# Compression blocks laid out by the projection, and the position added as they leave the turning bank

## The edit

`rawT` gets another layout: (kind, token pair in a block, group, block), written so by the projection, each token pair in the two places that overlapping blocks read. The position is added as the data leaves the turning bank: eight `tensor_tensor` of 64 x 128 elements for a tile stand for two copies of 64 x 512. The positions are loaded first thing and turned and copied in the constants. The compression has no bias products, no wait for their result, and an operand whose blocks lie side by side.

```diff
@@ -134,8 +134,7 @@
 
         self.w_in = [M.sb(f"w_in{i}", [P, KT, c1 - c0])[:] for i, (c0, c1) in enumerate(PROJ[:WHOLE])]
         for (c0, c1), room in zip(PROJ[WHOLE:], later):
-            flat = room[:].rearrange("p j s -> p (j s)")[:, 0:KT * (c1 - c0)]
-            self.w_in.append(flat.rearrange("p (k c) -> p k c", k=KT))
+            self.w_in.append(room[:, 0:KT * (c1 - c0)].rearrange("p (k c) -> p k c", k=KT))
         self.x_t = M.sb("x_t", [P, D])
         self.posp, self.freq = M.sb("posp", [P, NT + 1]), M.sb("freq", [P, NF])
         self.w_loaded, self.x_loaded = [M.sem(f"p_w{i}") for i in range(4)], M.sem("p_x")
@@ -146,6 +145,7 @@
         self.cmp_w1 = self.w_in[1].rearrange("p k c -> p (k c)").rearrange("p (c lp h) -> p c lp h", c=2, lp=LP)
         self.cmp_w2 = self.w_in[0].rearrange("p k c -> p (k c)")[:, 0:2 * DH].rearrange("p (c d) -> p c d", c=2)
         self.cmp_pos = M.sb("cpos", [2 * LP, 2 * DH])
+        self.posT = M.sb("cposT", [P, 2, LP])
         self.cmp_loaded, self.pos_loaded = M.sem("cc_ld"), M.sem("cc_ldp")
 
     def load_products(self, sp):
@@ -198,6 +198,7 @@
 
             ends = a["positions"].rearrange("b (n s) -> (b n) s", s=CMP_STRIDE)[1:1 + N_CMP, CMP_STRIDE - 1:CMP_STRIDE]
             sp.dma_start(posc_i[:], ends, allow_slow_non_contiguous=True).then_inc(ld_posc, 16)
+            F.load_positions(sp)
             F.load_products(sp)
 
         @block.gpsimd
@@ -243,6 +244,8 @@
             pe.wait_ge(masks, 10)
             pe.wait_ge(ld_rows, 64)
             pe.wait_ge(own, 1)
+            pe.wait_ge(F.pos_loaded, 16)
+            nc.tensor.transpose(pS[:, 2, 0:CMP_BLOCK], F.cmp_pos[:], C["ident"][0:CMP_BLOCK, 0:CMP_BLOCK])
             nc.tensor.transpose(pS[:, 0, 0:19], rows[:], C["ident"][0:19, 0:19])
             nc.tensor.transpose(pS[:, 1, 0:NT], pos_r[:], C["ident"][0:NT, 0:NT]).then_inc(tr, 1)
 
@@ -258,6 +261,7 @@
             dve.wait_ge(tr, 1)
             S.mark(nc.vector.tensor_copy(C["vec"][:], pS[:, 0, 0:19]))
             S.mark(nc.vector.tensor_copy(posp[:, 0:NT], pS[:, 1, 0:NT]))
+            S.mark(nc.vector.tensor_copy(F.posT[:], pS[:, 2, 0:CMP_BLOCK].rearrange("p (c l) -> p c l", c=2)))
             dve.wait_ge(masks, 10)
             S.mark(nc.vector.tensor_copy(C["iota"][:], C["iota_i"][:]))
             S.mark(nc.vector.tensor_copy(C["iota_p"][:], C["iota_p_i"][:]))
@@ -343,7 +347,6 @@
             sp.wait_ge(xs_ready, 1)
             sp.dma_start(x_t[:], x_rows[1]).then_inc(x_loaded, 16)
             F.load_weights(sp, range(WHOLE, 4))
-            F.load_positions(sp)
             with sp.Fori(2, NT) as t:
                 sp.wait_ge(xs_ready, t)
                 sp.dma_start(x_t[:], x_rows[bass.ds(t, 1)].rearrange("a p d -> (a p) d")).then_inc(x_loaded, 16)
@@ -596,8 +599,16 @@
             def late_y(t):
                 low_y(t, 2, y_odd)
                 dve.wait_ge(y_turned, 5 * t + 5)
-                nc.vector.tensor_copy(R["rawT"][0:DH, :, bass.ds(t * P + 1, P)], pY[0][0:DH])
-                nc.vector.tensor_copy(R["rawT"][DH:, :, bass.ds(t * P, P)], pY[0][DH:]).then_inc(y_even, 1)
+                for c in range(2):
+                    for q in range(2):
+                        for half in range(2):
+                            rows = slice(DH * half, DH * half + DH)
+                            of = pY[0][rows, 2 * c:2 * c + 2].rearrange("p g (j f two) -> p two f g j", f=8, two=2)
+                            pos = F.posT[rows, c, 8 * q:8 * q + 8].unsqueeze(2).unsqueeze(3).to_broadcast([DH, 8, 2, 8])
+                            last = nc.vector.tensor_tensor(
+                                R["rawT"][rows, c, 8 * q:8 * q + 8, :, bass.ds(t * 8 + 1 - q, 8)],
+                                of[:, half], pos, ALU.add)
+                last.then_inc(y_even, 1)
 
             def tile(t, S, last=False):
                 latents(t, S)
@@ -661,17 +672,14 @@
     LP = CMP_BLOCK // 2
     with ExitStack() as ctx:
         M = Mem(nc, ctx, C["sems"])
-        w1, w2, pos = F.cmp_w1, F.cmp_w2, F.cmp_pos
-        posT = M.sb("cposT", [P, 2, LP])
-        shift = M.sb("cshift", [P, 2])
+        w1, w2 = F.cmp_w1, F.cmp_w2
         sg, hid = M.sb("csg", [P, 2, G_NSA * N_CMP]), M.sb("chid", [P, 2, G_NSA * N_CMP])
         kc = M.sb("ckc", [64, G_NSA, DH])
         t1, t2 = M.sb("ct1", [64, G_NSA, 2, 8]), M.sb("ct2", [64, G_NSA, 2, 8])
         pH = [M.ps(f"cpH{i}", [P, 512]) for i in range(2)]
-        pB = [M.ps(f"cpB{i}", [P, 512]) for i in range(2)]
         pO, pT = M.ps("cpO", [64, 4, DH]), M.ps("cpT", [P, 4, P])
-        ld, ldp, turned, posT_ready = F.cmp_loaded, F.pos_loaded, M.sem("cc_turned"), M.sem("cc_posT")
-        shifted, hid_ready, sg_ready, silu = M.sem("cc_shift"), M.sem("cc_hid"), M.sem("cc_sg"), M.sem("cc_silu")
+        ld = F.cmp_loaded
+        hid_ready, sg_ready, silu = M.sem("cc_hid"), M.sem("cc_sg"), M.sem("cc_silu")
         out_ready, own, kc_ready, kc_turned = M.sem("cc_out"), M.sem("cc_own"), M.sem("cc_kc"), M.sem("cc_kct")
         zero, zero2 = M.sem("cc_zero"), M.sem("cc_zero2")
         block = ctx.enter_context(nc.Block())
@@ -686,17 +694,10 @@
         @block.vector
         def _(dve):
             S = Steps(own)
-            dve.wait_ge(turned, 1)
-            nc.vector.tensor_copy(posT[:], pT[:, 0, 0:2 * LP].rearrange("p (c l) -> p c l", c=2)
-                                  ).then_inc(posT_ready, 1)
-            dve.wait_ge(posT_ready, 1)
-            for c in range(2):
-                dve.wait_ge(hid_ready, 2 * c + 1)
-                nc.vector.tensor_copy(shift[:, c:c + 1], pB[c][:, 0:1]).then_inc(shifted, 1)
             for c in range(2):
                 dve.wait_ge(sg_ready, c + 1)
-                nc.vector.scalar_tensor_tensor(hid[:, c, :], pH[c][:, 0:G_NSA * N_CMP], shift[:, c:c + 1], sg[:, c, :],
-                                               ALU.add, ALU.mult).then_inc(silu, 1)
+                nc.vector.tensor_tensor(hid[:, c, :], pH[c][:, 0:G_NSA * N_CMP], sg[:, c, :], ALU.mult
+                                        ).then_inc(silu, 1)
             dve.wait_ge(zero2, 1)
             dve.wait_ge(out_ready, 1)
             S.mark(nc.vector.tensor_copy(kc[0:N_CMP], pO[0:N_CMP, 0:2, :]))
@@ -711,26 +712,16 @@
         @block.scalar
         def _(act):
             for c in range(2):
-                act.wait_ge(hid_ready, 2 * c + 2)
-                act.wait_ge(shifted, c + 1)
-                nc.scalar.activation(sg[:, c, :], pH[c][:, 0:G_NSA * N_CMP], ACT.Sigmoid, bias=shift[:, c:c + 1]
-                                     ).then_inc(sg_ready, 1)
+                act.wait_ge(hid_ready, c + 1)
+                nc.scalar.activation(sg[:, c, :], pH[c][:, 0:G_NSA * N_CMP], ACT.Sigmoid).then_inc(sg_ready, 1)
 
         @block.tensor
         def _(pe):
-            pe.wait_ge(ldp, 16)
-            nc.tensor.transpose(pT[:, 0, 0:2 * LP], pos[:], C["ident"][0:2 * LP, 0:2 * LP]).then_inc(turned, 1)
             pe.wait_ge(ld, 48)
-            pe.wait_ge(posT_ready, 1)
             for c in range(2):
                 for lp in range(LP):
-                    last = nc.tensor.matmul(pB[c][:, 0:1], w1[:, c, lp, :], posT[:, c, lp:lp + 1],
-                                            start=(lp == 0), stop=(lp == LP - 1))
-                last.then_inc(hid_ready, 1)
-                for lp in range(LP):
-                    c0 = 2 * lp + 1
-                    windows = R["rawT"][:, 2 * c:2 * c + 2, c0:c0 + CMP_STRIDE * (N_CMP - 1) + 1:CMP_STRIDE]
-                    last = nc.tensor.matmul(pH[c][:, 0:G_NSA * N_CMP], w1[:, c, lp, :], windows,
+                    last = nc.tensor.matmul(pH[c][:, 0:G_NSA * N_CMP], w1[:, c, lp, :],
+                                            R["rawT"][:, c, lp, :, 1:1 + N_CMP],
                                             start=(lp == 0), stop=(lp == LP - 1))
                 last.then_inc(hid_ready, 1)
             pe.wait_ge(silu, 2)
@@ -2265,8 +2256,9 @@
                 R["k_pe"] = M.sb("k_pe", [P, NT, ROPE])
                 with ExitStack() as blocks:
                     M = Mem(nc, blocks, C["sems"])
-                    R["rawT"] = M.sb("rawT", [P, 4, SEQ + 1])
-                    F = Ahead(nc, M, a, (R["latT"], R["rawT"]))
+                    R["rawT"] = M.sb("rawT", [P, 2, CMP_BLOCK // 2, G_NSA, N_CMP + 2])
+                    F = Ahead(nc, M, a, (R["latT"][:].rearrange("p j s -> p (j s)"),
+                                         R["rawT"][:].rearrange("p c l g n -> p (c l g n)")))
                     constants(nc, C, F, a)
                     project(nc, C, R, F, a)
                     compress(nc, C, R, F)
```

## What the kernel has to compute

```python
def compress(kv, pos_emb, w1, w2):          # kv: 1024 tokens x 2 groups x 64
    S = kv.shape[1]
    n_cmp = (S - CMP_BLOCK) // CMP_STRIDE + 1      # 63 blocks of 32, stride 16
    idx = jnp.arange(n_cmp)[:, None] * CMP_STRIDE + jnp.arange(CMP_BLOCK)[None, :]
    blocks = kv[:, idx] + pos_emb[:, None, :]
    hid = jax.nn.silu(jnp.einsum('bnlgd,ldh->bngh', blocks, w1))
    return hid @ w2
...
    kc = compress(k_c, cmp_pos[0], cmp_w1[0], cmp_w2[0])
    vc = compress(v_c, cmp_pos[1], cmp_w1[1], cmp_w2[1])
```

## The kernel as it stood

| | |
|---|---|
| measured, median of 3 (lowest to highest) | 2547.68 us (2545.14 to 2547.79) |
| the profiled execution: its time / its span | 2546.39 / 2544.5 us |
| PE busy | 2298.4 us (90%) |
| DVE busy | 1861.3 us (73%) |
| ACT busy | 1399.9 us (55%) |
| compression, first to last instruction | 216.9 to 246.3 us |

### Its profile

How to read it: one execution, slowest core, us unless ns; L and a number is a source line. 1 busy time by engine, 2 the same in 40 slices (tenths; PEclk the granted TensorE clock), 3 DMA queues, 4 the chain that set the end, 5 groups by cost and what they waited for, 6 DMA issues and landing times. The chain is left out here.

```text
span 2544.5 us, 39823 instructions
## 1 busy us (share of the span) xinstructions
PE 2298.4 (90%) x12759; PEld 1605.6 (63%) x12760; DVE 1861.3 (73%) x3380; ACT 1399.9 (55%) x1766; POOL 351.9 (14%) x254
## 2 busy tenths in 40 slices
PE   7997888888888957999999999999999999999993
PEld 5666555455555844677666667677667666667662
DVE  4342666677876666789887878899889887778883
ACT  4231444465654123576666656677667665556662
POOL 1110000000002211112112112121212112111211
PEclk9997999899998977999999999999999999999996
DMA  4001000000003524798878778889888877877974
GB/s 145 16 17 40 6 5 5 17 1 1 1 1 110 210 90 154 278 345 328 305 279 301 274 280 306 315 302 368 295 320 332 321 283 247 294 268 285 336 285 161
DMA packets 109750, 504.27 MB, mean 198 GB/s; under 512 B 12035, under 2 KB 21438, under 8 KB 75902
## 3 DMA queue, kind: packets, MB, share of 16 engines
q1 hardware_dynamic: 91358, 451.26, 46.1%
q0 software_dynamic: 16032, 43.92, 7.3%
q10 hardware_dynamic: 2304, 8.39, 0.8%
HBM read 467.22 MB, written 36.31 MB: 198 GB/s over the span
## 5 line engine op out<-in xcount | busy, mean ns | idle before, releaser
L1996 DVE TENSOR_TENSOR e_lo<-raw,e_hi 128x2048 fp32r<-128x2048 f32 x396 | 903.4, 2288 | 225.5 <-ACT e_hi L1917 224.3
L1917 ACT CAST e_hi<-raw 128x2048 fp32r<-128x2048 f32 x396 | 754.1, 1908 | 296.2 <-PE e_pU L1793 134.0
L1786 PE MATMUL e_pU<-e_hi,e_xhi 128*128 128x512 f32 x1056 | 313.3, 419 | 3.9 <-ACT e_hi L1917 3.8
L1786 PE MATMUL e_pU<-e_hi,e_xlo 128*128 128x512 f32 x1056 | 287.5, 394 | 0.0
L1793 PE MATMUL e_pU<-e_lo,e_xhi 128*128 128x512 f32 x1056 | 284.5, 391 | 0.0
L1786 PEld LDWEIGHTS e_pU<-e_hi,e_xhi 128*128 128x128 f32 x1056 | 186.0, 191 | 116.6 <-issue 65.0
L1786 PEld LDWEIGHTS e_pU<-e_hi,e_xlo 128*128 128x128 f32 x1056 | 201.3, 191 | 45.6
L1793 PEld LDWEIGHTS e_pU<-e_lo,e_xhi 128*128 128x128 f32 x1056 | 199.5, 189 | 43.1
L1729 POOL DMA_INDIRECT acc<-e_y,e_idx x33 | 62.6, 1897 | 916.7 <-ACT e_y L1940 916.7
L1786 PE MATMUL e_pD<-e_hi,e_hhi 128*128 128x512 f32 x528 | 159.4, 424 | 1.5 <-DVE e_hlo L2002 1.5
L1786 PE MATMUL e_pD<-e_hi,e_hlo 128*128 128x512 f32 x528 | 143.4, 393 | 0.0
(11 more groups left out here) (382 smaller groups left out, 3742.5 us busy)
## 6 DMA issues: line engine op xcount, KB each, us to landing
raw<-in_moe_w SPq DMA_DIRECT2D x396, 1024.0 KB, 7.8
x_t<-in_x SPq DMA_DIRECT2D x8, 512.0 KB, 3.4
raw<-in_w_out SPq DMA_DIRECT2D x8, 512.0 KB, 5.7
r_x<-in_x SPq DMA_DIRECT2D x8, 512.0 KB, 4.7
acc<-r_h ACTq DMA_DIRECT2D x8, 512.0 KB, 5.3
hn<-r_hn ACTq DMA_DIRECT2D x8, 512.0 KB, 4.5
f_h<-acc SPq DMA_DIRECT2D x8, 512.0 KB, 8.0
out<-f_o SPq DMA_DIRECT2D x8, 512.0 KB, 4.1
```

Source lines behind the costliest of these rows:

```text
L1786: last = T.matmul(bank(out, b), a[:, k, :], hi[sl][:, c0 + 512 * b:c0 + 512 * b + 512], start=first and a is a_hi and (k, c0) == steps[0], ...
L1917: nc.scalar.copy(hi[sl][:], raw[r][:]).then_inc(hi_ready, 1)
L1996: V.tensor_tensor(lo[sl][:], raw[r][:], hi[sl][:].bitcast(F32), ALU.subtract).then_inc(lo_ready, 1)
```

## Measured

Change in run time: -0.65%.

The changed kernel took 2529.72 us (median of 6, 2528.57 to 2534.51) against 2547.21 us (2545.12 to 2547.9) for the kernel before on the same chip: a ratio of 0.9935, 95% interval 0.9920 to 0.9951, so 12.5 to 20.4 us less. A later set on another occasion gave 2528.20 us and 0.9932 (0.9909 to 0.9955).

The account below looks back on a forecast made before the run. PE alone was taken to set the end of the compression stage. From 2547.7 us, minus 11.6 (bias passes and positions), minus 1.0 (windowed passes), plus 0.6 (adds, constants) gave 2535.7 us, range 2531.5 to 2540.5.

Parts of the forecast that it names:

- The direction: Whole kernel: faster at 0.93, within 0.2% at 0.04, slower at 0.03.
- the largest term: Compression: transposed positions and bias passes leave PE, 7.4 + 4.2 = 11.6 us less, all on the path.
- The bias products and the turn of the positions hold TensorE for 11.6 us, all on the path.: Compression: both go, 7.4 + 4.2 = 11.6 us, since the next stage starts only when this one has ended.
- With a contiguous operand the windowed passes gain 1 us, not 5, because the clock stays low for most of them.: Compression, 64 windowed passes: most at 0.22 us, some 18 at 0.14, so 12.5 to 14 us, gaining 1 us.
- its own counting: Compression: clock back about 10 us after the stage begins, some 18 passes at 0.14 us, the others at 0.22.
- The rest of the stage stays as it is.: Compression: the tail behind the products, 243 to 246 us, stays.
- The adds and the constants cost 0.6 us, and only the last tile shows the adds.: Projection's turning bank: eight adds for two copies, +0.4 us at the last tile; constants' transpose and copy, +0.2 us.
- All adds at 0.7 us each, 2569 us.: Projection: a tile takes 4.2 us more on DVE, PE waits in all eight, 2569 us; slower given 0.03.
- Behind the compression nothing changes.: Stages after the compression: no term in the sum; the next starts only when the compression has ended.

## Review

### Why the prediction missed

The direction and the largest term held, the size did not: 2535.7 us was forecast with a range of 2531.5 to 2540.5, and 2529.7 us was measured. The step that failed is what side-by-side columns give the 64 windowed passes: 1.0 us in the forecast, 5.3 us measured.

The main cause of the gain is that the 64 one-column bias passes, with the turn and copy of the positions ahead of them, no longer hold TensorE between the windowed ones: 11.4 us (216.96 to 224.37 and 231.37 to 235.40). With the bias side alone taken out of the kernel before, the stage behind the compression began 12.0 us earlier; with the whole change it began 15.0 us earlier. The other 3.0 us are what the new layout and the adds give net: against the run with the bias side alone taken out, the windowed passes take 8.8 us instead of 14.05, and they start 2.2 us later. That gain needs both parts of the change, because the one-column passes also keep TensorE's clock low for the passes behind them. With them put back into the changed kernel, the windowed passes took 12.4 us, so 3.6 us of their gain was gone, and the kernel took 2545.3 us, where it can't be told from the kernel before (ratio 0.9997, 0.9981 to 1.0013). With extra passes of 126 columns in the same places the clock rose after 4.9 us and stayed up, and all 128 passes took 16.9 us instead of 23.6. In the kernel before, the low clock by itself cost the windowed passes nothing: with their stride they took 14.2 us there, and 14.05 us in the run without the bias side, where the clock was at the upper level for all but the first 3 us.

Point by point:

- *The bias products and the turn of the positions hold TensorE for 11.6 us, all on the path.* Right. With the bias side alone taken out of the kernel before, the next stage began 12.0 us earlier, and was still 12.0 us ahead at the experts.
- *With a contiguous operand the windowed passes gain 1 us, not 5, because the clock stays low for most of them.* This is the step that failed. They gained 5.3 us, from 14.2 to 8.8. One half of its mechanism was right: the pass with stride takes the same time at either clock, and the contiguous one is faster only at the upper. With the stride put back alone the 64 passes took 14.03 us, and 14.05 us in the kernel before without its bias products, although there the clock was at the upper level for all but the first few us. The other half was not. The forecast let the clock stay low for 10 us after the stage begins, as in the profile before; it was low for 3 us. That long stretch belonged to the one-column products that the change removes, and the forecast carried it over to a kernel that no longer has them. By its own counting, 46 passes at 0.217 us and 18 at the measured 0.112 are 12.0 us, so the clock is 3.2 us of the miss of 4.3. Part of these 3.2 us is luck: the rise came 3.0 us after the first product in both profiles of the changed kernel, but 5.8 us after it with the stride put back and 4.9 us with the wide extra passes. By an estimate from 0.217 and 0.112 us a pass, a rise after 5.8 us would have taken 1.4 us off the gain. The contiguous pass at the upper level took 0.112 us where 0.14 was used; for those 18 passes that is 0.5 us. Behind that figure stood 0.13 us for a one-column pass "at the full clock", which was the mean of the second one-column block; but the clock fell inside that block (1.00 in 231 to 233, 0.83 in 233 to 235, 0.50 behind), so the mean mixes both levels. The last 0.6 us is rounding in the forecast: its own counting gave 12.5 us for the passes, and the sum took 1.0 us of gain from a span of 12.5 to 14.
- *The rest of the stage stays as it is.* Right within 0.3 us.
- *The adds and the constants cost 0.6 us, and only the last tile shows the adds.* Too small: the first product began 2.1 us later. Eight adds of 289 ns, started 0.30 us apart, take 2.40 us where two copies took 1.38: +1.0 instead of +0.4, because the price was that of an operation of 96 elements a partition between SBUF tiles, not of these adds. The adds of the tile before show too, by 0.25 us: TensorE went from the last tile's latents to its next turn in 2.58 us instead of 2.33. The constants gave the 0.2 us forecast (the first turn of the projection began at 12.45 instead of 12.23). The remaining 0.6 us arose in the first tile, whose third product began at 30.1 us in both profiles of the changed kernel instead of at 29.3; in two other kernels with the same projection it began at 29.3 and 29.1 us, so it is not put down to the change, and its cause stays open. This miss and that of the windowed passes have opposite signs, and 1.5 us of them cancelled.
- *All adds at 0.7 us each, 2569 us.* Did not happen: the adds took 0.29 us.
- *Behind the compression nothing changes.* The changed kernel was 15.0 us ahead at the next stage (12.0 in the forecast; 15.3 in a second profile) and 15.7 and 16.3 us at the experts. Taken off 2547.2 us, 16 us gives 2531.2, just outside the range. The rest of the median difference of 17.5 us (interval 12.5 to 20.4) is no more than scatter: the experts alone took from 1544 to 1555 us in kernels with the right values. So by how much the range was missed is in part chance; that the windowed passes gained 5.3 us and not 1 is not.

The Trainium skill, in "TensorE: Matmul & The Clock Gate", section "What's actually happening", states that the clock is set by how busy TensorE has been recently. Read as time without a gap, the trace agrees only in part. With the one-column products put back TensorE was busy for all 2.00 us of every 2 us from 219 on, with them until 225.3 and with windowed ones behind them, and the clock stayed at 0.50 until 229; with 126 columns in the same places it was at 0.93 in 223 to 225. And in the kernel before it fell from 1.00 to 0.50 between 233 and 235, inside a block of one-column products without a gap.

The Trainium skill, in "SBUF — State Buffer", section "Door 1: The DMA port swizzle", states that each access that goes to a new 16-byte line pays a penalty, so that four fp32 is as far as one strides for free. The trace agrees at the upper clock, with elements 16 fp32 apart: 0.215 us for a pass of 126 columns against 0.112. At the lower clock no run showed a price.

### What to carry to other kernels

Read a slow clock by what ran under it, and ask whether the change removes that: a forecast that takes away work must not keep the clock which that work had. Products of one column are dear out of all proportion to their arithmetic: at the lower clock such a pass held TensorE for 0.217 us, as long as a pass of 126 columns, and the full products behind them inherit the clock. Widening them was cheaper here than leaving them narrow. A layout is worth what the clock lets it be worth: side-by-side columns gave 1.8 us with the one-column products in place and 5.3 us without them. A mean over a block in which the clock changed is the price of neither level. A run that alters values ahead of a routed stage is judged by its own stage, not by the total.

### What the runs showed that was not expected

- 128 passes of 126 columns took 16.9 us, 64 of one column and 64 of 126 took 23.6 us, from the same start and with the same weight loads.
- An f32 pass with its 126 columns 16 floats apart took 0.22 us on average at both levels of the clock (with the stride put back, 0.215 us over 32 passes all at 1.00).
- The clock fell from 1.00 to 0.50 under 32 one-column passes that kept TensorE busy without a gap, in the kernel before and with these passes put back into the changed one.
- VectorE's adds took 289 ns writing runs of eight floats and 379 ns writing elements 16 floats apart. With the second, the first product of the compression came 3.3 us later, 1.3 us of it already at the last tile's latents.
- Leaving the positions out moved single turns of the experts by up to 7.5 us; a change of the routing would explain it, but was not read out.
